# The bias load moved behind the compression's loads, and the ends of two weight blocks taken by token block

## The chip, the cores and the metric

One core of one Trainium2 chip. The time is device microseconds of one execution. The kernel is hand-scheduled: each engine (TensorE or PE, VectorE or DVE, ScalarE or ACT, GpSimd or POOL, and SyncE or SP, which only issues DMAs) runs a program in a fixed order and waits on semaphores.

## The reference

Two transformer blocks in a row on 256 tokens of width 2048, float32, batch 1. The first has a mixer of four kinds of attention (one of them over compressed keys) and an MLP of squared ReLU; the second has a mixer of HGRN2 and Hyena heads, modulation by a conditioning vector, and again such an MLP. Cut to what the change touches:

```python
h = rmsnorm(x, g_mix_pre)
mix = hybrid_mixer(h, w_in, w_out, cmp_pe, phik_w1, phik_w2, phiv_w1, phiv_w2, fox_bias, rel_bias)
...
mix_lat = concatenate([a_lat, y_lat]).astype(x.dtype) @ w_out[layer]
x = x + g1 * mix_lat
x = x + g2 * _sq_relu_mlp(_modulate(_rmsnorm(x, norm2_g), sh2, sc2), w_mlp1, w_mlp2)
...
return _rmsnorm(x, final_norm_g)
```

`hybrid_mixer` adds a relative position bias (`rel_bias`, by bucket of distance) to the attention logits, and compresses keys and values of overlapping windows with two small matrices (`phi_w1`, `phi_w2`).

## The kernel before

All weights are streamed once from HBM, in 109 blocks of up to 512 columns and 2048 rows. A block is worked on in 8 units of 256 rows (`UPB = 8`). SP loads a block as four tiles (`w_raw`, two units each, `weight_tile`); a tile may be loaded when DVE has finished with the same tile of the block before. To keep float32 precision each weight is split in two: ACT writes the rounded upper part (`hi`, L707, tile `w_hi`) and DVE the rest (`lo`, L1266, tile `w_lo`). Both run four units ahead of PE (`SPLIT_LEAD = 4`): in slot s of block b they make unit s + 4 of b, or unit s - 4 of the next block. `w_hi` and `w_lo` have four places, so `hi` of a unit waits until PE has used the unit four before it (`unit_used`). PE multiplies upper by upper, upper by rest and rest by upper part into one of two PSUM tiles `p_gemm` (`G[b % 2]`), with the channels as output partitions (`gemm_half`, L2210) or the tokens (`gemm_tokens`, L2259: two token blocks `tb` of 128 tokens by 512 columns, six matmuls for each half unit; also L2236 in the projections).

The order on each engine is written out by hand: loops over blocks and slots, with other work at fixed slots. Three places matter here.

**The start** (blocks 0 to 11 project the first block's inputs). POOL issues the loads of the compression: `phi_w1` for keys and values (`W1C`, tile `cmp_w`, 2 MB each), then the keys and values themselves in eight small copies (`X2`, tile `cmp_x`). DVE adds a position term to them (`compress_in`, L1422, tile `cmp_z`, in slot 20), and PE multiplies (`compress`, L2372, in slot 21, between the halves of unit 21). The attention bias is built as a table (`tab`), stored to HBM by POOL (L525 for 8 heads, L547 for the other 16), and read back in skewed form in four loads (`load_bias`, L533, tile `att_bias`). DVE's slots 18 and 19 hold the steps of the gate's log-sigmoid (`misc_arg`, `misc_sums`), between which ACT does an Exp and a Ln.

**Block 75** (the last of `w_out_2`, columns 1536 to 2047 of the mixer's output). After it DVE multiplies by the gate row (`x_add`, L2071) and updates `x_res` (L2078), ACT squares and sums (L731), DVE and ACT make the inverse root (L1325, L736, L1330), DVE scales (`scale_u2`, L2086), PE transposes (`turn_u2`, L2307), ACT applies the modulation and rounds (L755, L758), DVE makes the rest (L1356), and only then can block 76 begin. PE does 12 filler matmuls meanwhile (`keep_busy`, L2335).

**The end.** The last 512 columns of the second MLP's output are two blocks of 256 columns, 107 and 108, so that the first half's addition, squares and gain run beside the second's matmuls. Then `down_last` (L2130, L2131), squares (L1241), the inverse root, scaling on ACT (L1248) and DVE (L2158 to L2163), and four stores of 512 KB by SP (L503), each with 512 columns of all tokens.

## Time and profile before

| what | us |
|---|---|
| median of the 3 runs shown | 2653.38 (2653.11 to 2654.56) |
| the profiled execution | 2653.91 |
| its span, first to last instruction | 2652.0 |
| PE busy | 2620.3 (99%) |
| DVE busy | 1861.2 (70%) |
| ACT busy | 1334.7 (50%) |
| POOL busy | 284.4 (11%) |
| mean granted TensorE clock | 0.997 |

The span is the time that the profile can explain; 1.9 us of the profiled execution lie around it. Busy shares are averages over the whole span; what a change at one place is worth is read there. In the rows below a line such as "12.34 0.56 DVE L100 ..." begins at 12.34 us from the span's start and lasts 0.56 us; in square brackets stands how long the engine was idle before it, and what ended that.

### The profile page before, as it was taken

To read this page: it belongs to the slowest core of one execution; us is meant where nothing else is said; L and a number is where in the kernel's file an instruction comes from. 1 tells how busy PE (TensorE), PEld (TensorE's weight loads), DVE (VectorE), ACT (ScalarE), POOL (GpSimd) and SP (SyncE) were. 2 spreads that over 40 slices of the span, in tenths; PEclk is the share of its full clock that TensorE was granted. 3 is DMA by queue.
4 is the path that set the end of the run, shared out by engine and by line. 5 is a ranking of instruction groups with operands and counts; after the bars stand their busy time and mean duration, and the time that the engine had idled before them with its cause. 6 is when DMAs were issued, how large, how long until landed. Compare 5 with 4: busy or idle time off the path is not lost.

```text
span 2652.0 us, 42430 instructions
## 1 busy us (share of the span) xinstructions
PE 2620.3 (99%) x17952; PEld 2383.5 (90%) x17952; DVE 1861.2 (70%) x2243; ACT 1334.7 (50%) x1796; POOL 284.4 (11%) x258
## 2 busy tenths in 40 slices
PE   9999999999999999999999999999999999999998
PEld 9788886998998988988999899999898898998997
DVE  5555666799999777787678967677556775445555
ACT  5454454554444444466774345666454444443443
POOL 1232321010000000000010211120000000000011
PEclk9999999999999999999999999999999999999999
DMA  9545554578778788876566734446657785555653
GB/s 309 161 155 159 154 173 142 191 259 289 282 280 292 261 310 294 300 264 214 172 215 239 270 121 156 144 148 217 219 178 251 253 301 196 191 190 191 191 182 120
DMA packets 289677, 572.32 MB, mean 216 GB/s; under 512 B 9878, under 2 KB 33201, under 8 KB 289040
## 3 DMA queue, kind: packets, MB, share of 16 engines
q1 hardware_dynamic: 283792, 548.69, 60.9%
q0 software_dynamic: 5696, 20.92, 2.7%
q8 instruction: 142, 2.33, 0.4%
q14 instruction: 47, 0.39, 0.0%
HBM read 565.78 MB, written 3.27 MB: 215 GB/s over the span
## 4 chain that ended last, share of the span: by engine, by line
PE 95%; DVE 2%; ACT 1%; issue 1%; POOL 0%; ACTq 0%; DVEq 0%; POOLq 0%
PE p_gemm L2210 51%; PE p_gemm L2259 32%; PE p_gemm L2236 3%; PE p_b L2430 1%; DVE w_lo L1266 1%; PE p_b L2461 1%; PE p_b L2628 1%; PE p_b L2637 1%; PE p_b L2524 1%; PE p_b L2289 0%; PE p_gemm L2229 0%; ACT w_hi L707 0%; PE p_b L2444 0%; PE p_b L2335 0%; PE p_b L2372 0%
## 5 line engine op out<-in xcount | busy, mean ns | idle before, releaser
L1266 DVE TENSOR_TENSOR w_lo<-w_raw,w_hi 128x1024 fp32r<-128x1024 f32 (+2 forms) x872 | 1065.9, 1227 | 676.2 <-ACT w_hi L707 674.7
L707 ACT ACTIVATE w_hi<-w_raw 128x1024 fp32r<-128x1024 f32 (+2 forms) x872 | 898.5, 1033 | 1186.0 <-PE p_gemm L2210 660.8
L2210 PE MATMUL p_gemm<-h_hi,w_hi 128*128 128x256 f32 x2920 | 828.1, 284 | 4.0 <-DVE w_lo L1266 1.9
L2210 PE MATMUL p_gemm<-h_lo,w_hi 128*128 128x256 f32 x2920 | 820.4, 281 | 0.0
L2210 PE MATMUL p_gemm<-h_hi,w_lo 128*128 128x256 f32 x2920 | 820.2, 281 | 0.0
L2210 PEld LDWEIGHTS p_gemm<-h_hi,w_hi 128*128 128x128 f32 x2920 | 550.1, 188 | 13.5 <-issue 5.7
L2210 PEld LDWEIGHTS p_gemm<-h_lo,w_hi 128*128 128x128 f32 x2920 | 550.3, 188 | 0.9
L2210 PEld LDWEIGHTS p_gemm<-h_hi,w_lo 128*128 128x128 f32 x2920 | 550.2, 188 | 0.0
L2259 PE MATMUL p_gemm<-w_hi,a_hi 128*128 128x512 f32 (+1 forms) x1056 | 405.1, 384 | 0.1
L2259 PE MATMUL p_gemm<-w_hi,a_lo 128*128 128x512 f32 (+1 forms) x1056 | 404.3, 383 | 0.0
L2259 PE MATMUL p_gemm<-w_lo,a_hi 128*128 128x512 f32 (+1 forms) x1056 | 404.1, 383 | 0.0
L1320 DVE SCALAR_TENSOR_TENSOR ada_w<-ada_w,silu_c 128x512 f32<-128x512 f32 x360 | 295.5, 821 | 7.4 <-DMA ada_w<-in_w_ada 7.0
L2210 PE MATMUL p_gemm<-a_hi,w_hi 128*128 128x256 f32 x1024 | 295.6, 289 | 0.0
L2210 PE MATMUL p_gemm<-a_lo,w_hi 128*128 128x256 f32 x1024 | 289.6, 283 | 0.0
L2210 PE MATMUL p_gemm<-a_hi,w_lo 128*128 128x256 f32 x1024 | 289.5, 283 | 0.0
L2259 PEld LDWEIGHTS p_gemm<-w_hi,a_hi 128*128 128x128 f32 x1056 | 198.5, 188 | 39.1 <-DVE w_lo L1266 0.3
L2259 PEld LDWEIGHTS p_gemm<-w_hi,a_lo 128*128 128x128 f32 x1056 | 198.5, 188 | 39.0
L2259 PEld LDWEIGHTS p_gemm<-w_lo,a_hi 128*128 128x128 f32 x1056 | 198.5, 188 | 38.4
L2210 PEld LDWEIGHTS p_gemm<-a_hi,w_hi 128*128 128x128 f32 x1024 | 196.0, 191 | 3.7 <-issue 2.3
L2210 PEld LDWEIGHTS p_gemm<-a_lo,w_hi 128*128 128x128 f32 x1024 | 196.2, 192 | 1.1 <-issue 1.0
L2210 PEld LDWEIGHTS p_gemm<-a_hi,w_lo 128*128 128x128 f32 x1024 | 196.1, 192 | 0.0
L601 POOL TENSOR_TENSOR relu<-relu 128x1024 f32<-128x1024 f32 x32 | 65.3, 2040 | 1142.2 <-ACT relu L932 1142.2
(420 smaller groups left out, 2483.8 us busy)
## 6 DMA issues: line engine op xcount, KB each, us to landing
w_raw<-in_w_mlp SPq DMA_DIRECT2D x124, 1024.0 KB, 5.2
w_raw<-in_w_in SPq DMA_DIRECT2D x107, 1024.0 KB, 5.4
ada_w<-in_w_ada SPq DMA_DIRECT2D x96, 1024.0 KB, 6.2
w_raw<-in_w_up SPq DMA_DIRECT2D x64, 1024.0 KB, 8.6
w_raw<-in_w_down SPq DMA_DIRECT2D x64, 1024.0 KB, 9.4
w_raw<-in_w_out SPq DMA_DIRECT2D x32, 1024.0 KB, 5.2
w_raw<-in_w_in SPq DMA_DIRECT2D x36, 768.0 KB, 4.7
cmp_w<-in_phi_w POOLq DMA_DIRECT2D x2, 2048.0 KB, 17.7
```

The lines of the kernel that those rows point to most:

```text
L601: pool.tensor_tensor(R2[:, :, :], R2[:, :, :], R2[:, :, :], ALU.mult).then_inc(S("relu2_ready"), 1)
L707: act.activation(WH[:, s % 4, :, 0:n], RAW[:, s // 2, 2 * (s % 2):2 * (s % 2) + 2, 0:n], ACT.Copy)\
L1266: dve.tensor_tensor(WL[:, s % 4, :, 0:n], RAW[:, s // 2, 2 * (s % 2):2 * (s % 2) + 2, 0:n], WH[:, s % 4, :, 0:n].bitcast(F32), ALU.subtrac ...
L1320: ins = dve.scalar_tensor_tensor(w, w, SIL[:, k, 0:1], before, ALU.mult, ALU.add)
L2210: ins = pe.matmul(dst, w[:, s % 4, kk, cols], x[:, k, :], start=k == 0 and m % 2 == 0 and i == 0, stop=k == KC - 1 and i == 2, skip_group_ ...
L2236: ins = pe.matmul(dst, x[:, k, toks], w[:, s % 4, kk, cols], start=first and i == 0 and (tb == 0 or b != V_HALF), stop=last and i == 2, sk ...
L2259: ins = pe.matmul(G[b % 2][:, tb, 0:n], x[:, k, toks], w[:, s % 4, kk, 0:n], start=k == 0 and i == 0, stop=k == KC - 1 and i == 2, skip_gr ...
L2430: ins = pe.matmul(ps[g][:, col:col + keys.shape[-1]], q[rows, P * z:P * z + P], keys[rows, :], start=True, stop=True)
L2461: ins = pe.matmul(ps[HD * g:HD * g + HD, queries], PJ[:, CH[vc], P * blk + HD * g:P * blk + HD * g + HD], PTS[:, g, probs], start=blk == 0 ...
L2524: ins = pe.matmul(ps[:, :], DF[:, i, dc, P * f:P * f + P], h[:, dc, :], start=dc == 0, stop=dc == 1)
L2628: ins = pe.matmul(ps[:, :], DG[:, i, tb, P * f:P * f + P], UN[:, tb, 512 * hf:512 * hf + 512], start=tb == 0, stop=tb == 1)
L2637: ins = pe.matmul(ps[:, 0:T], spec[:, f, P * c:P * c + P], DG[:, 2 + i, f, :], start=i == 0 and f == 0, stop=i == 1 and f == 1)
```

## The change

It has three parts, and one of names.

1. POOL issues `load_bias(0)` (and its wait for the stored table) behind the eight `cmp_x` copies, and the second table store, with its wait for the bias, behind the load of `causal`.
2. In block 75 the units 4 to 7 (`TB_FROM = 4`) are taken first for token block 0, all four, and then for token block 1 (`gemm_by_token_block`). `unit_used` is only counted in the second pass; the end of the first is told by `first_tokens`. Addition, sum of squares, inverse root and scaling are done for each token block by itself. The transposes are split as well, with 9 filler matmuls between the first two pairs, and PE's turn of the modulation rows goes ahead of unit 4.
3. Blocks 107 and 108 become one block of 512 columns, whose last four units are taken by token block too. Six stores take the place of four: two of 512 KB for token block 0, four of 256 KB for token block 1.
4. The semaphores `exp_c` and `lb_exp` become one, `sigmoid_exp`.

```diff
-            pool.wait_ge(S("tab_stored"), 16)
...
-            load_bias(0)
             pool.wait_ge(*gemm_read(0))
...
-            pool.wait_ge(S("bias_loaded"), 64)
-            pool.dma_start(tab_dram[8:24, :, 0:TABW], TAB[8:24, None, :].to_broadcast([16, SKEW, TABW])).then_inc(S("tab_stored"), 16)
+            pool.wait_ge(S("tab_stored"), 16)
+            load_bias(0)
             pool.wait_ge(S("cmp_z"), 1)
...
             pool.dma_start(CAUSAL[:, :], a["causal"]).then_inc(S("w2c_loaded"), 16)
+            pool.wait_ge(S("bias_loaded"), 64)
+            pool.dma_start(tab_dram[8:24, :, 0:TABW], TAB[8:24, None, :].to_broadcast([16, SKEW, TABW])).then_inc(S("tab_stored"), 16)
```

PE:

```diff
+            def gemm_by_token_block(b, top, rest):
+
+                for tb in range(2):
+                    for s in range(TB_FROM, UPB):
+                        if tb == 0:
+                            pe.wait_ge(S("lo_ready"), count(b, None, UPB, s + 1))
+                        for kk in range(2):
+                            k = 2 * s + kk
+                            for i, (w, x) in enumerate(((WH, top), (WL, top), (WH, rest))):
+                                ins = pe.matmul(G[b % 2][:, tb, :], x[:, k, P * tb:P * tb + P], w[:, s % 4, kk, :],
+                                                start=False, stop=k == KC - 1 and i == 2, skip_group_check=True)
+                        if tb == 1:
+                            ins.then_inc(S("unit_used"), 1)
+                    if tb == 0:
+                        ins.then_inc(S("first_tokens"), 1)
...
-            keep_busy(0, 12)
-            for j in range(3):
+            modulation_turn(2)
+            gemm_by_token_block(B_MLP2 - 1, MH, ML)
+            turn_u2(0, (0,))
+            keep_busy(3, 9)
+            turn_u2(0, (1,))
+            for j in range(1, 3):
                 turn_u2(j)
...
-            for s in range(UPB):
-                gemm_tokens(B_LAST + 1, s, AH, AL)
+            gemm_by_token_block(B_LAST, AH, AL)
```

DVE, block 75 and the end:

```diff
+            b = B_MLP2 - 1
+            for s in range(TB_FROM + 1):
+                slot(b, None, s)
+                ada_step(b, s)
+            dve.wait_ge(S("rows_out"), 4)
+            for tb in range(2):
+                if tb == 0:
+                    dve.wait_ge(S("first_tokens"), 1)
+                    own(dve.tensor_tensor(XADD[:, 0, :], G[b % 2][:, 0, :], GROW[:, :], ALU.mult))
+                else:
+                    dve.wait_ge(S("unit_used"), count(b + 1, None, UPB))
+                    dve.tensor_tensor(XADD[:, 1, :], G[b % 2][:, 1, :], GROW[:, :], ALU.mult).then_inc(gemm_read(b)[0], 1)
                     dve.wait_ge(*gemm_read(b))
+                x_piece = cols512(X, 3)[:, tb, :]
+                dve.tensor_tensor(x_piece, x_piece, XADD[:, tb, :], ALU.add).then_inc(S("x5_upd"), 1)
+                if tb == 0:
+                    slot(b, None, 5)
+                    ada_step(b, 5)
+                dve.wait_ge(S("sq"), SQ0[6] + 7 + tb)
+                sum_of(6, tb, SSP[:, 6, tb, 0:4])
+                inverse_of(6, tb)
+                scale_u2(0, tb)
+                scale_u2(1, tb)
+            slot(b, None, 6)
...
+            def down_last(b, tb):
+
+                if tb == 0:
+                    dve.wait_ge(S("first_tokens"), 2)
+                else:
+                    dve.wait_ge(S("unit_used"), count(b + 1, None, UPB))
+                x_piece = X[:, tb, 1536:2048]
+                own(dve.tensor_tensor(XADD[:, tb, :], G[b % 2][:, tb, :], G2B[:, 1536:2048], ALU.mult))
+                dve.tensor_tensor(x_piece, x_piece, XADD[:, tb, :], ALU.add).then_inc(S("x2_out"), 1)
+                dve.wait_ge(S("sq"), SQ0[7] + 7 + tb)
+                sum_of(7, tb, SSF[:, tb, 0:4])
+                inverse_of(7, tb)
+                dve.wait_ge(S("final_gained"), 3)
+                dve.tensor_scalar(Y[:, tb, 1024:1536], Y[:, tb, 1024:1536], RST[:, 7, tb:tb + 1], None, ALU.mult).then_inc(S("final_dve"), 1)
+                dve.scalar_tensor_tensor(Y[:, tb, 1536:2048], x_piece, RST[:, 7, tb:tb + 1], GFB[:, 1536:2048],
+                                         ALU.mult, ALU.mult).then_inc(S("final_dve"), 1)
```

ACT at the end, and SP's stores:

```diff
+            for tb in range(2):
+                act.wait_ge(S("x2_out"), 8 + tb)
+                act.wait_ge(S("sq"), SQ0[7] + 6 + tb)
+                act.activation(PB[2][:, :], X[:, tb, 1536:2048], ACT.Square, accum_out=SSF[:, tb, 3:4]).then_inc(S("sq"), 1)
+                root_of(7, tb)
+                act.wait_ge(S("rstd"), 9 + tb)
+                if tb == 0:
+                    act.wait_ge(S("final_gained"), 2)
+                for piece in ((Y[:, 0, 0:1024],), (Y[:, 1, 0:512], Y[:, 1, 512:1024]))[tb]:
+                    act.activation(piece, piece, ACT.Copy, scale=RST[:, 7, tb:tb + 1]).then_inc(S("final_act"), 1)
...
-            for i, (ready, n, m) in enumerate((("final_act", 1, 0), ("final_dve", 1, 2), ("final_act", 2, 1), ("final_dve", 2, 3))):
+            for ready, n, tb, c0, c1 in (("final_act", 1, 0, 0, 1024), ("final_dve", 2, 0, 1024, 2048), ("final_act", 2, 1, 0, 512),
+                                         ("final_dve", 3, 1, 1024, 1536), ("final_act", 3, 1, 512, 1024), ("final_dve", 4, 1, 1536, 2048)):
                 sp.wait_ge(S(ready), n)
```

How the order of instructions moves. First POOL at the start, before the change (the names after "L" and a number are written tile and source; W1C is `cmp_w_0`, `cmp_w_1`):

```order
L525 DMA tab_scratch<-tab 256x1x383 [waits tok_lo,tab_ready]
L526 DMA cmp_w_0_88<-in_phi_w 128x16x256
L533 DMA att_bias<-tab_scratch 32x8x256 [waits tab_stored]
L533 DMA att_bias<-tab_scratch 32x8x256 x3
L538 DMA cmp_w_1_89<-in_phi_w 128x16x256 [waits w1c_loaded,gemm_read0]
L544 DMA cmp_x_0_77<-proj 64x256 [waits gemm_read1]
```

And POOL in the changed kernel, from the last `cmp_x` copies on:

```order
L542 DMA cmp_x_1_78<-proj 64x256
L543 DMA cmp_x_1_78<-proj 64x255
L532 DMA att_bias<-tab_scratch 32x8x256 [waits tab_stored]
L532 DMA att_bias<-tab_scratch 32x8x256 x3
L548 DMA cmp_w_85<-in_phi_w 128x2x64 [waits cmp_z]
L548 DMA cmp_w_85<-in_phi_w 128x2x64
L551 DMA causal<-in_causal 128x384 [waits w2c_loaded,cmp_mm]
L553 DMA tab_scratch<-tab 512x1x383 [waits bias_loaded]
```

The four bias loads stand behind the copies of the compression's input, and the second table store behind `causal`.

DVE from the mixer's last block on, before (L1266 is `w_lo`; the four of them in a row are units 6 and 7 of block 75 and units 0 and 1 of block 76):

```order
L1266 TENSOR_TENSOR w_lo<-w_raw,w_hi 128x1024 [waits hi_ready] x4
L1752 TENSOR_TENSOR mod<-p_b,prm 128x16 [waits mod_turned]
L1765 SCALAR_TENSOR_TENSOR mod_gain<-mod,prm 128x16 [waits dve_own]
L1266 TENSOR_TENSOR w_lo<-w_raw,w_hi 128x1024 [waits dve_own,hi_ready]
L2071 TENSOR_TENSOR x_add<-p_gemm,gain_row 128x512 [waits rows_out,unit_used]
L2078 TENSOR_TENSOR x_res<-x_res,x_add 128x512 [waits dve_own]
L2071 TENSOR_TENSOR x_add<-p_gemm,gain_row 128x512
L2078 TENSOR_TENSOR x_res<-x_res,x_add 128x512 [waits gemm_read1]
```

And now (L1268 is `w_lo`; the three in a row end with unit 0 of block 76):

```order
L1268 TENSOR_TENSOR w_lo<-w_raw,w_hi 128x1024 [waits hi_ready] x3
L2094 TENSOR_TENSOR x_add<-p_gemm,gain_row 128x512 [waits first_tokens,rows_out]
L2100 TENSOR_TENSOR x_res<-x_res,x_add 128x512 [waits dve_own]
L1268 TENSOR_TENSOR w_lo<-w_raw,w_hi 128x1024 [waits hi_ready]
L1765 TENSOR_TENSOR mod<-p_b,prm 128x16 [waits mod_turned]
L1778 SCALAR_TENSOR_TENSOR mod_gain<-mod,prm 128x16 [waits dve_own]
L1331 TENSOR_REDUCE ss_sums<-ss_parts 128x1 [waits dve_own,sq]
L1337 RECIPROCAL ss_rstd<-ss_rstd 128x1 [waits std]
L2083 TENSOR_SCALAR y<-x_res,ss_rstd 128x512 [waits rstd]
L2083 TENSOR_SCALAR y<-x_res,ss_rstd 128x512
L2097 TENSOR_TENSOR x_add<-p_gemm,gain_row 128x512 [waits unit_used]
L2100 TENSOR_TENSOR x_res<-x_res,x_add 128x512 [waits gemm_read1]
```

Token block 0 goes through to its scaling before token block 1 is touched; one `w_lo` of block 76 stands ahead of it and one within it.

PE behind the last matmul of block 75 in the changed kernel (L2351 are transposes of `u2`, L2366 the filler):

```order
L2351 MATMUL p_b<-ident,y 128x128 [waits scaled,mod_ready]
L2351 MATMUL p_b<-ident,y 128x128
L2366 MATMUL p_b<-ones 128x256 [waits pT_out]
L2366 MATMUL p_b<-ones 128x256 x8
L2351 MATMUL p_b<-ident,y 128x128 [waits scaled]
```

Before, the 12 filler matmuls came first and all four transposes of the first piece behind them.

## Rows read from the trace of the kernel before

**Rows 1.** The chain of waits from 60 us on: start us, us, what.

```profile
60.62 15.40 PE p_gemm L2236 x66
76.02 6.17 issue
82.18 9.89 PE p_b L2372 x64
```

**Rows 2.** Timeline of DVE: units 20 and 21, and cmp_z.

```profile
69.06 2.36 DVE L1266 TENSOR_TENSOR w_lo<-w_raw,w_hi 128x1024 fp32r<-128x1024 f32 x2 [2.26 <-ACT w_hi L707]
...
80.14 1.94 DVE L1422 TENSOR_TENSOR cmp_z<-cmp_x,prm 128x240 f32<-128x240 f32 x4
```

**Rows 3.** Windows of 1 us, PE only: us, busy, PEclk, DMA share, GB/s.

```profile
81.00:82.00 1.00, 0.00 (x0) 0.53 0.97 370
...
87.00:88.00 1.00, 1.00 (x8) 0.56 0.09 33
```

**Rows 4.** The chain of waits from block 75 to block 76.

```profile
1905.54 8.42 PE p_gemm L2259 x36
...
1915.40 0.61 DVE x_add L2071
...
1918.25 0.89 DVE y L2086 x2
...
1919.27 0.64 PE p_b L2307 x4
...
1922.40 3.10 PE p_gemm L2210 x24
```

**Rows 5.** Windows of block 106 and of blocks 107 and 108 (PE, PEld, DVE, ACT, POOL).

```profile
2595.10:2616.90 21.80, 21.80 (x99) 18.06 (x98) 11.91 (x10) 8.54 (x12) 3.32 (x1) 1.00 0.32 99
2616.90:2640.30 23.40, 23.25 (x192) 22.84 (x190) 15.07 (x17) 10.35 (x22) 4.47 (x2) 1.00 0.21 69
```

**Rows 6.** Windows of 1 us at the end, all engines; the last columns as in rows 3.

```profile
2644.00:2645.00 1.00, 0.00 (x0) 0.00 (x0) 1.00 (x4) 1.00 (x3) 0.00 (x0) 0.73 0.00 0
2645.00:2646.00 1.00, 0.00 (x0) 0.00 (x0) 0.49 (x2) 0.86 (x2) 0.00 (x0) 0.50 0.44 168
2651.00:2652.00 1.00, 0.00 (x0) 0.00 (x0) 0.00 (x0) 0.00 (x0) 0.00 (x0) 0.50 0.11 37
```

**Rows 7.** Timeline of POOL: the bias loads and the last cmp_x copy.

```profile
39.82 2.36 POOL L533 DMA_DIRECT2D att_bias<-tab_scratch  x4 [8.57 <-DMA tab_scratch<-tab]
...
70.74 0.52 POOL L545 DMA_DIRECT2D cmp_x<-proj  x1
```

**Rows 8.** Timeline of ACT: the upper parts of units 20 and 21.

```profile
67.97 2.01 ACT L707 ACTIVATE w_hi<-w_raw 128x1024 fp32r<-128x1024 f32 x2 [3.75 <-DMA w_raw<-in_w_in]
```

**Rows 9.** Tile w_raw, the one load issued between 45 and 46 us.

```profile
DMA to landing us min/median/max: 22.4/22.4/22.4
```

**Rows 10.** Tile cmp_x, its eight copies.

```profile
DMA to landing us min/median/max: 4.6/4.9/6.1
```

**Rows 11.** Tile att_bias: its first reader, and its twelve loads' landing.

```profile
L1529 DVE SCALAR_TENSOR_TENSOR att_e<-p_b,att_bias x16: 360/425/426, 104.9 to 367.0; 128x256 f32<-128x256 f32 x16
...
DMA to landing us min/median/max: 4.1/5.9/15.6
```

**Rows 12.** Timelines of ACT, DVE and PE in block 75 and behind it.

```profile
1905.28 1.06 ACT L707 ACTIVATE w_hi<-w_raw 128x1024 fp32r<-128x1024 f32 x1 [1.17 <-PE p_gemm L2259]
...
1911.03 0.17 DVE L1765 SCALAR_TENSOR_TENSOR mod_gain<-mod,prm 128x16 f32<-128x16 f32 x1
1912.41 1.23 DVE L1266 TENSOR_TENSOR w_lo<-w_raw,w_hi 128x1024 fp32r<-128x1024 f32 x1 [1.20 <-ACT w_hi L707]
...
1913.79 5.34 PE L2335 MATMUL p_b<-ones 128*128 128x256 f32 x24
```

**Rows 13.** The chain of waits: the first scaling of the output.

```profile
2643.30 0.72 ACT y L1248
```

**Rows 14.** Timeline of SP: the four stores of the output.

```profile
2644.66 3.10 SPq L503 DMA_DIRECT2D out_n<-y  x4
```

More of the change, by code:

```diff
@@ L69 @@
 B_LAST = 107
+TB_FROM = 4
 UPB = 8
@@ L466, in mlp_group @@
                     w, col = (w_up, part * D + q * 512) if up else (w_down, (q - 4) * 512)
-                    for b, half in ((b0 + q, 0),) if b0 + q < B_LAST else ((B_LAST, 0), (B_LAST + 1, 1)):
-                        n = P * block_chunks(b)
-                        for j in range(4):
-                            weight_tile(b, j, rows(w, j * 4 * P if up else part * D + j * 4 * P, col + n * half, n))
+                    for j in range(4):
+                        weight_tile(b0 + q, j, rows(w, j * 4 * P if up else part * D + j * 4 * P, col, 512))
             x_tok = a["x"].rearrange("(z p) d -> p z d", p=P)
@@ L678, in _ @@
                 mlp_squares(B_MLP2 + GB * g)
-            for m in range(4):
-                cols = slice(512 * m, 512 * m + (512 if m < 3 else 256))
+            for m in range(3):
+                cols = slice(512 * m, 512 * m + 512)
                 pool.wait_ge(S("x2_out"), 5 + m)
@@ L736, in root, with root_of @@
                 act.activation(RST[:, n, :], SSS[:, n, :], ACT.Sqrt, bias=prm("eps"), scale=1.0 / D).then_inc(S("std"), 1)
+            def root_of(n, tb):
+                k = n + 1 + (n - 6) + tb
+                act.wait_ge(S("ss"), k)
+                act.activation(RST[:, n, tb:tb + 1], SSS[:, n, tb:tb + 1], ACT.Sqrt, bias=prm("eps"), scale=1.0 / D).then_inc(S("std"), 1)
             def root_table():
@@ L1201, in _ @@
                 squares(6, tb, 3, cols512(X, 3)[:, tb, :], PB[2][:, :])
-            root(6)
+                root_of(6, tb)
+            slot(B_MLP2 - 1, None, UPB - 2)
             def u2_half(j):
@@ L2053, in _ @@
             mixed_lo(3)
-            for b in range(B_WOUT2, B_MLP2):
+            for b in range(B_WOUT2, B_MLP2 - 1):
                 m = b - B_WOUT2
@@ L2133, in _ @@
             for g in range(GROUPS):
                 b0, acts0 = B_MLP2 + GB * g, 4 * g + 4 * GROUPS
-                for q in range(GB + g // (GROUPS - 1)):
+                for q in range(GB):
                     for s in range(UPB):
-                        slot(b0 + q, None, s, b0 + q == B_LAST + 1)
+                        slot(b0 + q, None, s, b0 + q == B_LAST)
                         ada_step(b0 + q, s)
@@ L2319, in turn_x1, with turn_u2 @@
                 ins.then_inc(S("turned"), 1)
-            def turn_u2(j):
-                turn(6, j, j % 3, Y, T * j, 2 * (j // 2) + 2, "tok_hi")
+            def turn_u2(j, tbs=(0, 1)):
+                if tbs[0] == 0:
+                    bank(j % 3, "tok_hi", TURN0[6] + j + 1)
+                for tb in tbs:
+                    pe.wait_ge(S("scaled"), SCALED0[6] + ((1, 3) if j < 2 else (2, 4) if j < 4 else (2 * (j // 2) + 1, 2 * (j // 2) + 2))[tb])
+                    for cc in range(2):
+                        ins = pe.transpose(PB[j % 3][:, T * cc + P * tb:T * cc + P * tb + P],
+                                           Y[:, tb, T * j + P * cc:T * j + P * cc + P], IDN[:, :])
+                if tbs[-1] == 1:
+                    ins.then_inc(S("turned"), 1)
             def turn_piece(n, j):
@@ L2739, in _ @@
                 m = b - B_WOUT2
-                for s in range(UPB):
+                for s in range(UPB if b < B_MLP2 - 1 else TB_FROM):
                     gemm_tokens(b, s, MH, ML, ("m_lo", 0) if b == B_WOUT2 else None)
@@ L2757, in _ @@
                     b = B_MLP2 + GB * g + q
-                    for s in range(UPB):
+                    for s in range(UPB if b < B_LAST else TB_FROM):
                         mlp_block(b, q, s, 4 * g + 4 * GROUPS, ("tok_lo", TURN0[6]) if b == B_MLP2 else None)
@@ L2763, in _ @@
                             ada_total(b)
-            for s in range(UPB):
-                gemm_tokens(B_LAST + 1, s, AH, AL)
+            gemm_by_token_block(B_LAST, AH, AL)
 def kernel(**x):
```

104 lines of the change are left out of this document (26 added, 78 removed).

## The prediction

> **What bounds the kernel now.** I read the page first: TensorE is busy in all but one per cent of the span, so only its gaps and the program's end can give time. The chain of waits and the timelines of single engines then show three places that the change touches.
>
> The first is the compression. PE ends the first half of unit 21 (block 2) at 76.02, stands for 6.17 us, and starts the 64 compression matmuls at 82.18 [rows 1]. What it waits for is cmp_z, whose four additions end at 82.08 on DVE [rows 2]. During the stand the granted clock falls: 0.53 in the microsecond from 81, so to half speed at about 81.06, and 0.56 in that from 87, so back at about 87.88 [rows 3].
>
> The second is the turn from block 75 to block 76. The last matmuls of block 75 end at 1913.96 and the first of block 76 start at 1922.40 [rows 4], 8.44 us in which PE does only filler and transposes while DVE and ACT run one serial chain.
>
> The third is the end: matmuls until 2640.3 [rows 5], then scaling, and stores that move bytes from within 2645 to 2651.1 [rows 6].
>
> **Term A, the bias load moved (gain 2.8).** The four bias loads (128 partitions of 8 times 256 numbers of 4 bytes, 1.05 MB) are issued by POOL from 39.8 on [rows 7], where they share the DMA engines with the weight tiles, and come back after the eight cmp_x loads, the last of which goes at 70.7 now [rows 7], so at about 71. Who waited? ACT's w_hi pair for units 20 and 21 stood 3.75 us for its tile and started at 67.97 [rows 8]; that tile was issued at 45.6 and took 22.4 us to land [rows 9]. Everything up to cmp_z hangs on this pair in order of program: the w_lo pair until 71.42 [rows 2], the gate's sigmoid steps that ping between DVE and ACT, two more w_lo, cmp_z. Taking out 1.05 MB at the 370 GB/s of a full stretch [rows 3] frees 2.8 us before the tile lands. The other limit is PE: w_hi of unit 21 needs unit 17 used. Block 2 started at 60.62 and did 5.5 units in 15.40 us, 2.80 each [rows 1], so unit 17 is used at 66.22, w_hi of unit 21 ends at 67.3 instead of 69.98, and the w_lo pair at 68.55 instead of 71.42. The chain moves by at most 2.87; I take 2.8. From below it is 0 (if the freed turns go to the compression's own 2 MB weights); a loss is excluded on this piece, as nothing is added ahead of the tile. The cmp_x loads move earlier too or stay, and even as they are they land at 76.8 (70.7 and 6.1 us at most) [rows 7, 10], before DVE wants them at 80.14 − 2.8 = 77.3. So the stand becomes 6.17 − 2.8 = 3.4 us.
>
> **Term B, the clock (gain 2.85).** With full clock from its start, the part of the compression between 82.18 and 87.88 (5.7 us at half speed) takes half as long: the 9.89 us [rows 1] become 7.04. In this trace the clock fell 5.0 us after PE stopped at 76.02, and at the end of the program, where PE stops at 2640.3, at about 2644.73 (0.73 in the microsecond from 2644) [rows 6], 4.4 us after. A stand of 3.4 us is shorter than both. So I take the full 2.85, with 0 as the other end.
>
> What the moved loads collide with: they now run from 71 to about 87 beside block 3's weights, and the 0.77 MB table store goes behind the compression. The bias is first read at 104.9, which becomes 99.2; a landing time of 15.6 us at the most puts it there by 90 [rows 11]. POOL's later waits (for cmp_z, for the compression matmuls) let the second store and the filter loads go at about 87 to 91, long before they are used. I cost them at nothing; the cover is those 9 us.
>
> **Term C, block 75 by token block (loss 1.1).** PE's amount is unchanged: 36 matmuls took 8.42 [rows 4], so 24 take 5.6, the first half is complete at about 1908.4 and the second at 1913.96 as before. The gain should come from DVE working on token block 0 in between. But in DVE's new order w_lo of unit 0 of block 76 stands ahead of that work, and its w_hi needs unit 4 of block 75 used by both halves: 1.4 us into the second pass, 1909.7. Before it went at 1905.28. So w_hi ends at 1910.75 and w_lo (1.23) at 1912.0 [rows 12], and DVE begins 2.0 us, not 5.6 us, ahead of PE's end. Then one engine does in series: addition and update of half 0 (1.44 before, from 1913.96 to 1915.40 [rows 4]; to 1913.4), w_lo of unit 1 and two modulation steps of 0.17 and their waits (1.2 + 0.4 [rows 12]; to 1915.05), the sum, ACT's root and the inverse (0.7, half of the 1.41 that the next interval holds beside addition and update, as ACT's squares are over by then; to 1915.75), two scalings (0.89 [rows 4]; to 1916.6). Half 1 so starts at 1916.6 where before its addition started at 1915.40. From there to the first scaling took 2.85 (1915.40 to 1918.25), and one scaling 0.44 [rows 4]: 1919.9 instead of 1919.14. In PE's new order the nine filler matmuls stand behind the transposes of half 0, which can go when DVE's first scaling is out at 1916.2; they begin at 1916.6 and take 9 × 5.34/12 = 4.0 [rows 12], so PE is free only at 1920.6. Two transposes instead of four save 0.2 of 0.64 [rows 4], and the rest to block 76 is as before: 1922.40 − 1919.92 = 2.48. Sum: 1920.6 + 0.4 + 2.5 = 1923.5, or 1.1 later. Ends: 2.1 earlier, if DVE did work on half 0 during PE's second pass, so that 2.85 + 0.44 + 0.4 + 2.5 after 1913.96 remain; 1.6 later, if the filler starts half a microsecond later.
>
> **Term D, the last block (gain 5.1).** Two narrow blocks of 256 columns become one of 512. They take 23.4 us for 192 matmuls where a wide block takes 21.8 for 96 [rows 5]: 1.6. Behind it the work on half 0 is hidden beside PE's second pass of 5.6 us (it needs 2.85 + 1.2), and there is no w_lo in DVE's way, as no block follows. Half 1 needs the same 2.85 after PE's end (now 2640.3 less 1.6) that I read at 1915.40, so the root is there 0.1 earlier relative to PE than before (2643.30 [rows 13]). Then: first of four quarter stores after one ACT piece of 0.72 [rows 13] instead of two; bytes flow 0.9 us after the first issue (2644.66 [rows 14] to 2645.56, as 0.44 of the microsecond from 2645 is busy [rows 6]); now 1.05 MB instead of 2.1 remain, at 2.1 MB in 5.55 us so 2.8; and 0.9 from the last byte (2651.1) to the end [rows 6]. 2.9 + 0.7 + 0.9 + 2.8 + 0.9 = 8.2 us after PE's end, where it was 11.7: 3.5. Ends: 2.4, if the four small stores' issues (four took 3.10 [rows 14]) and not the bytes set the pace, with 0.8 each; 4.0, if they overlap better.
> The Trainium skill (DMA: Bandwidth & Descriptors, Anatomy of one DMA) speaks against more and smaller stores: it gives each DMA about 2.0 us of fixed cost beside its bytes at 436 GB/s. By the page the last quarter, issued at about 2644.2, would end 2.6 us later at 2646.8, by my sum at 2647.0; this trace's four stores overlap, so that only the last one's fixed part is seen.
>
> **Sum.** 2.8 + 2.85 − 1.1 + 5.1 = 9.65, so a span of 2642.3 and 2644.3 for the profiled execution, whose time is 2653.91. The median of the runs shown is 0.5 lower, which makes 2643.8.
>
> **Rivals.** (1) The clock falls all the same. For it: PE stands 3.4 us, and the clock is given back late (5.7 us into the compression). Against it: both falls seen came after 4.4 us or more. Term B goes: 2646.6. Chance 0.15.
> (2) The bias load was not what held the tile: the landing of 22.4 us is the backlog of four tiles and 4 MB of compression weights, and 0 of A and B comes. Against it: 1.05 MB less is less backlog whoever is served first. 2653.4 − 4.0 = 2649.4. Chance 0.09.
> (3) Token block 0 of block 75 is worked on beside PE after all, as the change says. Against it is the order of DVE alone. 2.1 gained for 1.1 lost: 2640.6. Chance 0.06.
> (4) Slower: the bias, now loaded 31 us later, is late for the first logits. DVE waits there, and DVE also makes every w_lo, so PE stops a few units later. It decides when the bias lands after 99.2, and the kernel is slower than before when it lands after about 99.2 + 9.65 = 109, at 112 for example 2656.5. Against it: that is 38 us after issue, and the longest seen was 15.6. Chance 0.03.
>
> **Numbers.** The forecast case has 0.67. The range 2641.5 to 2648.0 holds it with its bounds and rival 1, 0.82 in all. No change means within 0.2%, or 5.3 us, about what a measurement of this kernel tells apart: rival 2 lies there, 0.09; slower 0.03; faster 0.88.
>
> **What would show it.** PE's stand before the compression of 3.4 us, a granted clock of 1.00 through it and 64 matmuls in about 7.0; the w_hi pair of units 20 and 21 released by PE, not by a DMA; in block 75 DVE's first addition after a w_lo that ends at 1912.0 less what was gained before, and the interval from the last matmul of block 75 to the first of block 76 of 9.5 instead of 8.44; last matmul to span's end 8.2 instead of 11.7. A stand of 6 us, a clock of 0.5 within the compression, or an interval at block 76 under 7 us would prove the step wrong that it belongs to.

## The result and the profile after

| | us |
|---|---|
| the kernel before, median of 11 runs | 2654.17 (2652.45 to 2656.26) |
| the changed kernel, median of 11 runs | 2647.86 (2643.98 to 2649.76) |
| ratio | 0.9977, 95% interval 0.9969 to 0.9985 |
| its profiled execution, and span | 2648.79, 2646.6 |
| mean granted TensorE clock | 0.997 |

The change gains 6.3 us where 9.65 were forecast. The span is 2646.6, against 2652.0 before and 2642.3 forecast. Three places tell where the rest went. (A stand is a stretch in which PE does nothing; half 0 and half 1 are token blocks 0 and 1.)

**The compression.** The chain of waits from 61 us on (start us, us, what), against [rows 1]:

```profile
61.30 15.40 PE p_gemm L2243 x66
76.71 3.16 issue
79.87 8.79 PE p_b L2403 x64
```

The stand is 3.16 us instead of 6.17. The timeline of ACT shows who releases the two upper parts that waited for a DMA in [rows 8]:

```profile
64.20 1.06 ACT L707 ACTIVATE w_hi<-w_raw 128x1024 fp32r<-128x1024 f32 x1 [1.74 <-PE p_gemm L2243]
67.00 1.06 ACT L707 ACTIVATE w_hi<-w_raw 128x1024 fp32r<-128x1024 f32 x1 [1.74 <-PE p_gemm L2243]
```

The name in the brackets is PE, as the prediction had it: the tile is no longer late. But the 64 matmuls take 8.79 us, not 7.04. Windows of 1 us, all engines (us; busy of PE, PEld, DVE, ACT, POOL; granted clock, DMA share, GB/s):

```profile
80.00:81.00 1.00, 1.00 (x7) 0.55 (x6) 0.90 (x1) 0.00 (x0) 0.94 (x2) 0.53 1.00 340
...
83.00:84.00 1.00, 1.00 (x10) 0.60 (x8) 0.00 (x0) 0.00 (x0) 0.00 (x0) 0.76 0.09 35
84.00:85.00 1.00, 1.00 (x12) 0.63 (x10) 0.00 (x0) 0.00 (x0) 0.00 (x0) 1.00 0.04 12
```

0.53 in the microsecond from 80 is half speed from 80.06 on: 3.35 us after PE stopped and 0.2 us after it had begun again. It was back at about 83.5.

**Block 75.** The timeline of DVE (in brackets the idle time before, and what ended it):

```profile
1907.72 1.23 DVE L1268 TENSOR_TENSOR w_lo<-w_raw,w_hi 128x1024 fp32r<-128x1024 f32 x1 [6.18 <-ACT w_hi L707]
1908.87 0.68 DVE L2094 TENSOR_TENSOR x_add<-p_gemm,gain_row 128x512 f32<-128x512 f32 x1
...
1913.37 0.69 DVE L2097 TENSOR_TENSOR x_add<-p_gemm,gain_row 128x512 f32<-128x512 f32 x1
...
1916.29 0.88 DVE L2083 TENSOR_SCALAR y<-x_res,ss_rstd 128x512 f32<-128x512 f32 x2
```

And the timeline of PE:

```profile
1910.22 0.39 PE L2279 MATMUL p_gemm<-w_hi,m_lo 128*128 128x512 f32 x1
1913.21 0.66 PE L2351 MATMUL p_b<-ident,y 128*128 128x128 f32 x2 [2.59 <-DVE y L2083]
1913.66 5.42 PE L2366 MATMUL p_b<-ones 128*128 128x256 f32 x18
1918.92 1.25 PE L2351 MATMUL p_b<-ident,y 128*128 128x128 f32 x10
1921.80 0.39 PE L2217 MATMUL p_gemm<-h_hi,w_hi 128*128 128x256 f32 x1 [1.62 <-DVE h_lo L1369]
```

DVE idles 6.18 us until ACT's upper part is there, makes `w_lo` and only then adds half 0, at 1908.87, 1.7 us ahead of PE's end at 1910.61 (1910.22 and 0.39). The first piece of half 1 is scaled at 1916.7 (half of the 0.88 that begins at 1916.29), yet its transposes go only at 1919.08: the filler stands ahead of them. The nine filler matmuls (18 records) were to take 4.0 us. In the chain of waits they take 5.21; the timeline, which also counts where they overlap the transposes, has 5.42. The reason is in these windows (as above):

```profile
1910.00:1911.00 1.00, 0.61 (x3) 0.19 (x1) 1.00 (x2) 0.99 (x4) 0.00 (x0) 1.00 0.00 0
...
1913.00:1914.00 1.00, 0.79 (x3) 0.82 (x4) 1.00 (x3) 0.00 (x0) 0.00 (x0) 0.51 0.90 215
...
1916.00:1917.00 1.00, 1.00 (x6) 0.83 (x5) 0.87 (x3) 1.00 (x2) 0.00 (x0) 0.79 0.76 213
```

PE stood 2.6 us, and the clock fell at 1913.02, 2.4 us after PE had stopped. From PE's last matmul of block 75 to its first of block 76 pass 11.19 us, where it was 8.44 [rows 4] and 9.5 was forecast.

**The end.** The chain of waits:

```profile
2627.16 10.89 PE p_gemm L2279 x48
...
2640.99 0.72 ACT y L1251
2641.72 0.61 ACTq L186
```

The windows:

```profile
2642.00:2643.00 1.00, 0.00 (x0) 0.00 (x0) 0.14 (x1) 0.33 (x1) 0.00 (x0) 0.50 0.43 160
...
2645.00:2646.00 1.00, 0.00 (x0) 0.00 (x0) 0.00 (x0) 0.00 (x0) 0.00 (x0) 0.50 0.38 139
```

PE ends at 2638.05; the first scaling starts 2.94 later, bytes flow from 2642.57 to 2645.4, and the span ends at 2646.6: 8.55 us, where it was 11.7 and 8.2 was forecast.

Against the forecast, the 4.3 us are: block 2 starts 0.7 later (61.30 for 60.62), the stand is 0.24 shorter, the compression 1.75 longer, block 75's interval 1.65 longer, the end 0.35 longer; 4.2 in all. The start of block 2 lay between 60.1 and 61.4 in the profiles below, whatever they changed, so I give its 0.7 no cause.

### The profile page after: what moved, and what is told of

Its sections match the earlier page's. It is cut to its first block, busy times and chain, and to the rows that moved or that the text cites. A ratio compares the mean times of both kernels' runs of the same rounds, so it can differ in the third digit from the quotient of the medians.

```text
span 2646.6 us, 42197 instructions
## 1 busy us (share of the span) xinstructions
PE 2617.9 (99%) x17850; PEld 2378.0 (90%) x17850; DVE 1859.5 (70%) x2235; ACT 1333.2 (50%) x1785; POOL 282.9 (11%) x257
## 4 chain that ended last, share of the span: by engine, by line
PE 95%; DVE 2%; ACT 1%; issue 1%; DMA 0%; SPq 0%; POOL 0%; ACTq 0%; DVEq 0%
PE p_gemm L2217 51%; PE p_gemm L2266 32%; PE p_gemm L2243 3%; PE p_b L2461 1%; PE p_gemm L2279 1%; PE p_b L2492 1%; DVE w_lo L1268 1%; PE p_b L2659 1%; ACT w_hi L707 1%; PE p_b L2668 1%; PE p_b L2555 1%; PE p_b L2312 0%; PE p_gemm L2236 0%; DMA w_raw<-in_w_in 0%; PE p_b L2475 0%
## 5 line engine op out<-in xcount | busy, mean ns | idle before, releaser
L1268 DVE TENSOR_TENSOR w_lo<-w_raw,w_hi 128x1024 fp32r<-128x1024 f32 (+1 forms) x864 | 1063.9, 1235 | 673.1 <-ACT w_hi L707 672.1
L707 ACT ACTIVATE w_hi<-w_raw 128x1024 fp32r<-128x1024 f32 (+1 forms) x864 | 897.1, 1040 | 1180.5 <-PE p_gemm L2217 667.5
L2266 PE MATMUL p_gemm<-w_hi,a_hi 128*128 128x512 f32 x1008 | 393.1, 390 | 0.0
L2266 PE MATMUL p_gemm<-w_hi,a_lo 128*128 128x512 f32 x1008 | 392.4, 389 | 0.0
L2266 PE MATMUL p_gemm<-w_lo,a_hi 128*128 128x512 f32 x1008 | 392.3, 389 | 0.0
L2266 PEld LDWEIGHTS p_gemm<-w_hi,a_lo 128*128 128x128 f32 x1008 | 189.2, 188 | 39.7
L2266 PEld LDWEIGHTS p_gemm<-w_hi,a_hi 128*128 128x128 f32 x1008 | 189.2, 188 | 39.5
L2266 PEld LDWEIGHTS p_gemm<-w_lo,a_hi 128*128 128x128 f32 x1008 | 189.2, 188 | 38.9
```

The lines of the kernel that those rows point to most:

```text
L707: act.activation(WH[:, s % 4, :, 0:n], RAW[:, s // 2, 2 * (s % 2):2 * (s % 2) + 2, 0:n], ACT.Copy)\
L1268: dve.tensor_tensor(WL[:, s % 4, :, 0:n], RAW[:, s // 2, 2 * (s % 2):2 * (s % 2) + 2, 0:n], WH[:, s % 4, :, 0:n].bitcast(F32), ALU.subtrac ...
L2266: ins = pe.matmul(G[b % 2][:, tb, 0:n], x[:, k, toks], w[:, s % 4, kk, 0:n], start=k == 0 and i == 0, stop=k == KC - 1 and i == 2, skip_gr ...
```

## The experiments

Two questions: do the parts cost what the traces say, each alone, and is it the stand of PE that costs the clock? The table has all timed runs; each is told below, and r1 to r4, which were profiled once each, behind them.

| kernel | median | before, same chip | ratio, 95% interval |
|---|---|---|---|
| e1: bias moved only | 2649.73 | 2653.87 | 0.9984, 0.9975 to 0.9993 |
| e2: block 75 only | 2657.01 | 2653.87 | 1.0010, 1.0001 to 1.0018 |
| e3: last block only | 2648.65 | 2653.87 | 0.9982, 0.9973 to 0.9991 |
| e4: changed, filler at the compression | 2645.94 | 2653.87 | 0.9971, 0.9959 to 0.9982 |
| e5: changed, filler of block 75 split | 2645.87 | 2654.04 | 0.9971, 0.9960 to 0.9983 |
| e6: changed, half 0 first | 2644.23 | 2654.04 | 0.9966, 0.9953 to 0.9978 |
| e7: e4 without block 75's part | 2643.47 | 2654.04 | 0.9961, 0.9948 to 0.9975 |
| e8: e4 and e6 together | 2642.72 | 2654.04 | 0.9959, 0.9947 to 0.9972 |
| e9: e8, modulation steps early | 2641.08 | 2653.70 | 0.9950, 0.9938 to 0.9963 |
| e10: before, filler at the compression | 2651.78 | 2653.70 | 0.9992, 0.9983 to 1.0001 |
| e11: e9 with two stores for four | 2641.72 | 2653.70 | 0.9954, 0.9941 to 0.9966 |
| e12: e9 without block 75's filler | 2644.52 | 2653.70 | 0.9962, 0.9949 to 0.9974 |

The changed kernel has a measurement of its own (2647.86, its kernel before 2654.17). Where a variant is compared with it below, the medians come from two measurements, whose kernels before lie up to 0.5 us apart. The intervals of e4 to e8 and of e12 overlap that of the changed kernel; those of e9 and e11 lie wholly below it.

### Each part alone: e1, e2, e3

e1 is the kernel before with POOL's part of the diff (part 1) and nothing else; e2 has the parts at block 75 (part 2), e3 those at the last block (part 3); both also have the shared semaphore (part 4), and the counts of the norm's semaphores fitted to it.

> The kernel before with the bias load behind the compression's loads and nothing else. Theory by the two traces: PE's stand before the compression is 3.2 us instead of 6.17 (gain 3.0), the clock still falls at about 80 us, in the first half microsecond of the compression, and the 64 compression matmuls take 8.8 instead of 9.89 (gain 1.1): 4.1 us less than before. Rival by the forecast: the clock stays, 7.0 for the 64 matmuls, 5.7 less. Second rival, that the stand shrank for another part's sake: no change.

> The kernel before with block 75 by token block (and the shared name for two semaphores) and nothing else. Theory by the two traces: the interval from the last matmul of block 75 to the first of block 76 is 11.3 instead of 8.44, since PE's clock falls to half during a stand of 2.6 us and the nine filler matmuls behind the first transposes then take 5.2, so 2.9 us slower than before. Rival by the forecast: the clock stays, the filler takes 4.0, 1.1 slower. Second rival, that the delay in the changed kernel came with other parts: no change.

> The kernel before with the last two narrow blocks made one, by token block, with six stores, and nothing else. Theory by the two traces: 1.6 us from the matmuls and 3.1 us behind the last matmul (8.55 instead of 11.7): 4.7 less than before. Rival, that the end is shorter only because another part moved the loads of the last blocks: less than 3 us gained. By the forecast: 5.1.

Measured: −4.1, +3.1 and −5.2 us. They sum to −6.2, and the whole change gave −6.3: the parts add. e3 was to give 4.7; in its profile 8.5 us pass from PE's last matmul to the span's end, as in the changed kernel. Block 75's part is a loss by itself, which the interval of its ratio just tells from no change. Its profile has the same features as the changed kernel's: the filler at block 75 in the chain of waits of e2,

```profile
1917.98 0.41 PE p_b L2371 x2
1918.39 5.58 PE p_b L2386 x18
...
1926.68 3.10 PE p_gemm L2237 x24
```

The last row, the first of block 76, begins 11.3 us after PE stopped at 1915.4. In e1 the chain of waits has the shorter stand, but the compression is as long as before:

```profile
76.45 3.17 issue
79.63 9.89 PE p_b L2372 x64
```

The clock had fallen at 78.5, while PE still stood, and was back at 85.3 (windows as above):

```profile
78.00:79.00 1.00, 0.00 (x0) 0.00 (x0) 1.00 (x4) 0.00 (x0) 0.00 (x0) 0.74 0.94 166
...
85.00:86.00 1.00, 1.00 (x10) 0.59 (x8) 0.00 (x0) 0.00 (x0) 0.00 (x0) 0.84 0.00 0
```

So in this profile the clock gave nothing, where in the changed kernel's it gave 1.1, with the same stand. The expectation had the 64 matmuls at 8.8: its clock step missed in the profiled execution, which took 2651.27, and that the median met its 4.1 us is no support for that step. The eleven runs lie between 2647.70 and 2651.72.

### Filler at the compression: e4, e10

In the changed kernel (e4) and, with 13 for 7, in the kernel before (e10):

```diff
                 if s == S_CMM:
+                    keep_busy(3, 7)
                     compress()
```

> The changed kernel with seven filler matmuls (3.1 us at full clock) ahead of the wait for cmp_z and the compression. Theory (the clock falls because PE stands before the compression): the granted clock stays at 1.00 through the compression, its 64 matmuls take 7.05 instead of 8.79, 1.7 us less than the changed kernel, 8.0 less than before. Rival (the compression's own matmuls or the loads beside them lower the clock): it falls as before, 8.8 again, and the time is that of the changed kernel or up to 0.5 more, as the filler may end late.

> The kernel before with thirteen filler matmuls ahead of the compression (5.8 us of its stand of 6.17) and nothing else. Theory (the stand, and nothing in the compression, lowers the clock): the clock stays at 1.00, the 64 matmuls take 7.05 instead of 9.89, 2.8 us less than before. Rival (the fall comes from the compression itself): 9.9 again, the time of before. This is what the clock was worth in the kernel before, measured by itself.

e4's chain of waits:

```profile
75.94 3.02 PE p_b L2366 x14
78.96 0.18 issue
79.14 7.10 PE p_b L2403 x64
```

e10's:

```profile
76.54 5.61 PE p_b L2335 x26
82.15 0.53 issue
82.68 7.10 PE p_b L2372 x64
```

With PE kept at work the granted clock is 1.00 throughout, and the 64 matmuls take 7.10 in both (7.04 was forecast). So the compression itself does not lower the clock; the stand before it does. e10 is the stronger witness: in all three profiles with the compression's code as it was before (the kernel before, e2, e3) the clock fell during the stand, before the first matmul. The gain in the median is 1.9 us for each, and neither is told from nothing: the interval of e10 holds 1, those of e4 and the changed kernel overlap. e10 was to give 2.8. In the profile its compression is 2.79 shorter than in [rows 1]; but the same 64 matmuls take 8.36 in e3's profile and 9.71 in e2's, so what the clock costs the kernel before is itself 1.3 to 2.8 us, and the median may give less.

### Block 75: e5, e6, e7, e8

e5 puts part of the filler where PE stands:

```diff
             gemm_by_token_block(B_MLP2 - 1, MH, ML)
+            keep_busy(3, 5)
             turn_u2(0, (0,))
-            keep_busy(3, 9)
+            keep_busy(3, 6)
             turn_u2(0, (1,))
```

> The changed kernel with five of block 75's filler matmuls directly behind its last matmul and six behind the transposes of half 0, instead of nine behind them. Theory (PE's stand of 2.6 us costs the clock, and nine filler matmuls at half speed, 5.2 us, then hold PE 2.3 us after half 1 is scaled): the clock stays at 1.00, eleven filler matmuls take 0.445 each, the six end with DVE's scaling of half 1, and the interval to block 76 is 8.9 instead of 11.3, so 2.4 us less than the changed kernel. Rival (DVE's chain for half 1 sets block 76, whatever PE does): 11.3 again, no change against the changed kernel.

2645.87 is 2.0 less than the changed kernel, and the interval to block 76 is 9.15 (8.9 expected). The rival falls: PE's filler, not DVE's chain, had set block 76. What was not expected is in this row of e5's chain of waits and this window (columns as above):

```profile
1917.59 4.62 PE p_gemm L2217 x24
...
1917.00:1918.00 1.00, 0.41 (x2) 0.42 (x3) 1.00 (x3) 0.97 (x3) 0.00 (x0) 0.89 1.03 434
```

The first 24 matmuls of block 76 take 4.62 where they took 3.10 [rows 4]: the clock fell after all, at 1917.8, once the matmuls had begun. PE had stood no longer than 1.62 us in one piece there, just before them, and 0.42 and 0.62 us earlier.

e6 changes the order, so that half 0 is worked on before the split of units 0 and 1 of block 76. On DVE (ACT alike: root and squares of half 0 ahead of `slot(..., 4)` and `slot(..., 5)`; filler 6 for 9):

```diff
-            for s in range(TB_FROM + 1):
+            for s in range(TB_FROM):
                 slot(b, None, s)
...
-                if tb == 0:
-                    slot(b, None, 5)
+                if tb == 1:
                     ada_step(b, 5)
                 dve.wait_ge(S("sq"), SQ0[6] + 7 + tb)
...
                 scale_u2(1, tb)
-            slot(b, None, 6)
+                if tb == 0:
+                    slot(b, None, 4)
+                    ada_step(b, 4)
+            slot(b, None, 5)
```

and `slot(..., 6)` behind the second `rest_mod`.

> The changed kernel with another order at block 75: ACT squares half 0 and takes its root, and DVE adds, sums and scales half 0, before either makes units 0 and 1 of block 76; six filler matmuls instead of nine. Theory (the order on DVE and ACT keeps half 0 from being worked on beside PE's second pass, rival 3 of the prediction): DVE's first addition starts about 5.6 us before PE's last matmul instead of 1.7, half 1's chain follows directly on PE's end, the interval to block 76 is 6.2 instead of 11.3, so 5 us less than the changed kernel and 2.2 less at this place than before. Rival (the split of units 0 and 1 then comes too late, or the bound is elsewhere, as in the turn of the first rows): 8.4 or more, at most 2.9 less than the changed kernel.

e6's timeline of DVE:

```profile
1902.88 0.69 DVE L2097 TENSOR_TENSOR x_add<-p_gemm,gain_row 128x512 f32<-128x512 f32 x1 [3.75 <-PE p_gemm L2286]
...
1905.81 0.88 DVE L2086 TENSOR_SCALAR y<-x_res,ss_rstd 128x512 f32<-128x512 f32 x2
...
1908.25 0.69 DVE L2100 TENSOR_TENSOR x_add<-p_gemm,gain_row 128x512 f32<-128x512 f32 x1 [0.43 <-PE p_gemm L2286]
```

Half 0 is added 5.35 us ahead of PE's end and scaled by 1906.7, and half 1 follows on PE's end at once, as the theory said. But the interval is 9.28, not 6.2, and the time is 3.6 less than the changed kernel's, not 5. e6's timeline of PE says why:

```profile
1910.08 0.45 PE L2358 MATMUL p_b<-ident,y 128*128 128x128 f32 x2 [1.86 <-DVEq L1782]
1910.35 4.44 PE L2373 MATMUL p_b<-ones 128*128 128x256 f32 x12
```

The transposes of half 0 wait, with their data ready for 3.4 us, for DVE at L1782, the signal `mod_ready` behind the two modulation steps (`mod`, `mod_gain`): the first of them reads its rows from PSUM tile 0, the tile that the transposes write. I had moved it behind half 1's update. Behind those 1.86 us the clock fell once more (0.69 in the microsecond from 1910, so at 1910.4), and six filler matmuls took 4.27 in the chain of waits.

e7 leaves block 75 as before and keeps the rest with e4's filler; e8 is e4 and e6 in one.

> The changed kernel without its part at block 75 (that stands as before) and with seven filler matmuls ahead of the compression. If the parts add (bias with the clock kept, and the last block; by the four runs so far -1.9 for the filler and -3.1 for leaving block 75's part out, against the changed kernel): 5.0 less than the changed kernel, 11.1 less than before. Rival (parts don't add, as loads move): 3 less or fewer.

> The changed kernel with both: seven filler matmuls ahead of the compression, and the order at block 75 in which half 0 goes ahead of the split of units 0 and 1 of block 76. If both theories hold: 1.9 and 5.0 less than the changed kernel, so 6.9, and 13 less than before. If the order brings nothing over leaving block 75 as it was: equal to the changed kernel without that part and with the filler, 11.1 less than before.

e7: 10.6 less than before (11.1 expected); its interval to block 76 is 8.44 as before. e8: 11.3 less, only 0.75 less than e7, so 13 was wrong and the second statement came close. In e8 PE stood 1.86 us in the same place, for the same PSUM tile (a bank), but the clock stayed, and the interval was 7.59.

### The bank: e9, and the filler's worth: e12

```diff
             for s in range(TB_FROM):
                 slot(b, None, s)
                 ada_step(b, s)
+            ada_step(b, 5)
             dve.wait_ge(S("rows_out"), 4)
...
-                if tb == 1:
-                    ada_step(b, 5)
```

> The kernel with filler and order (the run before this one with both), with one more move: DVE's two modulation steps of slot 5 go ahead of half 0's addition. Theory (half 0's transposes waited until 1910.95 for the PSUM bank whose modulation rows DVE read last, though half 0 had been scaled at about 1907.6; PE stood 1.85 us for that, and the six filler matmuls behind them ended 1.5 us after half 1 was scaled): the transposes follow PE's last matmul at once, the filler ends with half 1's scaling, the interval to block 76 is 6.1 instead of 7.6, so 1.5 us less than that kernel and 2.3 less than the changed kernel without its part at block 75 and with the first filler. Rival (DVE's chain for half 1, not the bank, sets block 76): 7.6 again, no change.

> As the run with the modulation steps moved, without the six filler matmuls between the transposes of half 0 and of half 1. Theory (the filler's use is the clock, its cost nothing as long as it ends with half 1's scaling): block 76 starts at the same distance from block 75, but PE has stood 3 us, the clock is at 0.5 in the first microseconds of block 76, and the time is 1 to 2.5 us more. Rival (a stand of that length often costs no clock): no change.

e9's timeline of PE:

```profile
1907.94 0.38 PE L2357 MATMUL p_b<-ident,y 128*128 128x128 f32 x2
1908.16 2.75 PE L2372 MATMUL p_b<-ones 128*128 128x256 f32 x12
1911.61 1.31 PE L2357 MATMUL p_b<-ident,y 128*128 128x128 f32 x10 [0.70 <-DVE y L2086]
1914.55 0.39 PE L2223 MATMUL p_gemm<-h_hi,w_hi 128*128 128x256 f32 x1 [1.63 <-DVE h_lo L1372]
```

The transposes follow the last matmul without a gap, the filler ends 0.7 us before half 1 is scaled, and the interval is 6.43 (6.1 expected): 2.0 less than before. 2641.08 is the fastest of all, 12.6 less than before and 6.8 less than the changed kernel; its interval against before excludes 1 and lies wholly below the changed kernel's. That block 75 can gain by token block is thereby shown at its place in the trace; the change as made lost there. In the times, e9 gains 12.6 and e7, which leaves block 75 as before, 10.6: the same 2.0, but their intervals overlap.

e12 leaves out the line `keep_busy(3, 6)`. Its chain of waits:

```profile
1914.21 5.38 PE p_gemm L2223 x24
1919.59 0.44 PE p_b L2357 x4
```

The interval is 6.42, the same, but the first 24 matmuls take 5.38 for 3.10: half speed from 1912.5 to 1919.3. The median is 3.4 more than e9's (the profile alone shows 2.3; 1 to 2.5 was expected). The filler costs nothing here and is worth 2.3 us by the profiles at this place, 3.4 by the medians. Each of e12's five runs (2643.10 and more) is slower than each of e9's (2641.51 and less).

### Fewer stores: e11

e9 with the four quarter stores of half 1 put together to two:

```diff
-("final_act", 2, 1, 0, 512), ("final_dve", 3, 1, 1024, 1536), ("final_act", 3, 1, 512, 1024), ("final_dve", 4, 1, 1536, 2048)
+("final_act", 3, 1, 0, 1024), ("final_dve", 4, 1, 1024, 2048)
```

> As the run with the modulation steps moved, with the four quarter stores of half 1 put together to two of 512 KB. Theory (the bytes set the end, and the fixed parts of stores in flight overlap): the first of the two can only be issued when ACT has scaled both of its pieces, 0.6 us later than the first quarter, so bytes start later and the end comes 0.3 to 0.7 us later. Rival by the Trainium skill (DMA: Bandwidth & Descriptors, Anatomy of one DMA: a fixed cost of about 2 us for each DMA): fewer stores end earlier, by up to 1 us.

The median is 0.6 more, but the intervals are nearly the same and the profiles say nothing between them: from PE's last matmul to the span's end 8.63 with two and 8.53 with four. The theory's 0.3 to 0.7 is not shown, and the rival's gain did not come. From issue to landing stores of 256 KB took 2.7 us in the changed kernel and those of 512 KB 3.2: most of it is there for either size. The Trainium skill (DMA: Bandwidth & Descriptors, Anatomy of one DMA) fits 2.0 us and the bytes at 436 GB/s to one DMA on GpSimd's path, which would be 2.6 and 3.2 us as an estimate. These stores are SP's, and the trace agrees within 0.1 us. What the rival took from that page, less time for fewer stores, is not seen at the end of the kernel, as stores in flight overlap.

### Is the fall of the clock the kernel's or the execution's? r1 to r4

In e5 and e6 PE stood 3.17 us before the compression, as in the changed kernel and e1, and yet the 64 matmuls took 7.10. So the changed kernel, its text unchanged, was profiled four times more, in another measurement, in which the one run of the kernel before took 2651.8.

> The changed kernel itself, profiled once more. Its stand before the compression was 3.16 us and its clock fell; in two kernels with the same code and the same stand of 3.17 at that place the clock stayed, in one it fell earlier. Theory (whether a stand of this length costs the clock is a matter of the execution, not of the code): over four such profiles the 64 compression matmuls take 7.1 in some and 8.8 to 9.9 in others, nine filler matmuls at block 75 take 4.0 in some and 5 or more in others, and the times differ by these sums. Rival (something in the changed kernel, as its loads, sets it): 8.8 and 5.2 in all four.

> The changed kernel itself, second of four further profiles: the same expectation as for the first of them.

> The changed kernel itself, third of four further profiles: the same expectation as for the first of them.

> The changed kernel itself, fourth of four further profiles: the same expectation as for the first of them.

| profile | compression, 64 matmuls | filler at block 75, nine | span | time |
|---|---|---|---|---|
| the first one | 8.79 | 5.21 | 2646.6 | 2648.79 |
| r1 | 7.10 | 5.28 | 2644.4 | 2646.29 |
| r2 | 7.10 | 3.89 | 2642.5 | 2644.33 |
| r3 | 7.10 | 5.31 | 2644.5 | 2646.39 |
| r4 | 7.10 | 5.29 | 2644.5 | 2646.74 |

The same program has three different spans (2646.6, 2644.4 to 2644.5, 2642.5), and most of the difference is what the clock did in the two places; the start of block 2 gives a few tenths more. The rival falls. r2's chain of waits at the start,

```profile
60.50 15.39 PE p_gemm L2243 x66
75.89 3.18 issue
79.07 7.10 PE p_b L2403 x64
```

and r2's timeline of PE at block 75:

```profile
1910.73 0.41 PE L2351 MATMUL p_b<-ident,y 128*128 128x128 f32 x2 [2.59 <-DVE y L2083]
1910.98 4.05 PE L2366 MATMUL p_b<-ones 128*128 128x256 f32 x18
...
1917.75 0.39 PE L2217 MATMUL p_gemm<-h_hi,w_hi 128*128 128x256 f32 x1 [1.63 <-DVE h_lo L1369]
```

show the case that I had forecast: PE stands the same 2.59 us, the clock stays, the interval is 9.61 (forecast 9.5) and the span 2642.5 (forecast 2642.3). It is one in five. One of the eleven runs of the first measurement, 2643.98 with a clock of 0.999, is by its span of 2642.1 probably another one; no trace of it shows what the clock did.

## Why the prediction was wrong

- **Term A (forecast 2.8, measured 3.0): right, in mechanism and size.** The stand is 3.16, and PE, not a DMA, releases both upper parts; e1, with this part alone, has 3.17. Rival 2 falls. The stand of the old code is not one number either: 6.40 in e3's profile and 7.12 in e2's, so the gain is about 3 to 4 us by the profile that one starts from.
- **Term B (forecast 2.85, in the profile 1.1): the step that failed is the rule it went by.** "A stand of 3.4 us is shorter than both" took two falls, 5.0 and 4.4 us after PE had stopped, for the earliest possible. (The second was read 0.3 us too late: 0.73 in the microsecond from 2644 puts it at 2644.46, 4.2 us after; 3.4 is shorter than that too.) The runs show falls 3.35 us (the changed kernel) and 2.0 us (e1) after it at this very place, 2.2 us in e2 and e3, whose stand is the old long one, and 2.0 us at the end of the changed kernel. Over the eight profiles with this stand and no filler (the changed kernel five times, e1, e5, e6) the clock stayed in six. So the full 2.85 was the likelier value and not a safe one, and rival 1 is not one alternative but a draw in each execution, which came in two of the eight profiles, where 0.15 was given.
- **Term C (loss forecast 1.1, measured 2.75 in the profile; e2, that part alone, 3.1): this step failed, and beyond its own bound of 1.6.** The order was read rightly: DVE adds half 0 behind the `w_lo`, 1.7 us ahead of PE's end, half 1 is scaled late, and the filler is what PE waits for. What was not priced is that the change puts PE's first wait ahead of the filler. Before, the filler followed the matmuls directly; now PE stands 2.6 us and "9 × 5.34/12 = 4.0" used a duration from rows at full clock. In six of the seven profiles of this code (the changed kernel five times, e2, e4) the clock fell and the filler took 5.1 to 5.6. I applied the question of the clock to term B and not to term C, where the stand was new.
- **Term D (forecast 5.1, measured 1.6 + 3.15 = 4.75; e3 alone 5.2): right.** The 0.35 lie behind the last byte, 1.2 us to the span's end for 0.9.
- **Rivals 3 and 4.** Rival 3 did not come, for the reason given; e9 shows what it was worth, 2.0 us (forecast 2.1), but it needed ACT's order and the PSUM tile too, not "the order of DVE alone". The late bias of rival 4 did not come.

The forecast of 2643.8 is so the time of the best executions. By its five profiles the changed kernel pays the clock at block 75 in most executions and at the compression in some; for the ten of the eleven runs of which no trace is at hand that is inferred, and how often each comes stays open. That the measured 2647.86 lies just inside the range of 2641.5 to 2648.0 is in part luck: its upper end stood there for rival 1, the loss of term B, while in the profile a part as large as term B's comes from the half clock of term C, which no rival named.

## What to carry to other kernels

When work is split in halves so that one runs beside the other, write down for the first half every engine's next instruction and every buffer that it needs: here the split of the next weights on ACT and DVE, and a PSUM tile whose reader stood elsewhere, each took the gain away. Filler goes directly behind the last matmul and ends with the wait; a wait ahead of it can cost more than it hides. And price a new stand of TensorE, here already one of 1.86 us, as a chance of the half clock, from several profiles of one kernel, not from the falls of one.

## What the runs showed of the hardware

The time from PE's stop to the fall of the granted clock (to 0.5, so 1.2 for 2.4 GHz) was not constant, in the same place and program. At the end of the program, where nothing restarts PE, it was 4.2 us in the kernel before, 2.0 in the changed kernel, 3.1 in r2, 4.2 in e3 and 5.1 in e8. That row of r2, in windows of PE alone (its last matmul ended at 2633.97):

```profile
2636.00:2637.00 1.00, 0.00 (x0) 1.00 0.10 37
2637.00:2638.00 1.00, 0.00 (x0) 0.52 0.00 0
```

The fall can also come after PE has resumed: 0.2 us into the compression in the changed kernel, 0.3 us after the transposes of e6 began, whose stand was 1.86 us only, and 0.2 us into block 76 in e5, behind one of 1.62 us. In e8 the same stand of 1.86 us cost nothing. So the length of a stand does not decide alone, and what else does is not shown. The Trainium skill (TensorE: Matmul & The Clock Gate, Part 1: The HAM clock gate) says that the chip's look at the engine's activity runs freely and does not start anew with the kernel, so that the moment at which the rate changes varies. On that point these runs agree: the fall at the end came 2.0 and 3.1 us after PE's stop in two executions of one program.
